# Latent attention heads: the sum of squares formed by two rounded products of ones

**Profiler page.** The page is one execution under the profiler, slowest core; times in us unless marked ns, Lnnn a source line. Parts: engine busy times, 40 slices in busy tenths (PEclk is TensorE's granted clock), DMA queues, the critical chain, the costliest instruction groups (busy, mean ns, idle before and its releaser), DMA issues.

```text
span 3960.1 us, 52969 instructions
## 1 busy us (share of the span) xinstructions
PE 3836.5 (97%) x21454; PEld 2918.0 (74%) x21454; DVE 2657.0 (67%) x3297; ACT 1913.0 (48%) x2724; POOL 581.6 (15%) x656
## 2 busy tenths in 40 slices
PE   8999999999999999999999879999999999999999
PEld 5776567787776567787753467888888888888887
DVE  4336966676336876644245572989889868898898
ACT  4226865423326765423346543544545654444454
POOL 0010111101010111201028851000000340000010
PEclk9999999999999999999999999999999999999999
DMA  4111000152110100021100011212111101111111
GB/s 184 52 46 35 13 1 1 66 215 92 62 46 24 24 1 1 33 101 70 55 33 1 4 44 44 74 54 75 43 54 64 54 33 54 65 53 54 64 54 64
DMA packets 56147, 208.31 MB, mean 53 GB/s; under 512 B 14560, under 2 KB 15200, under 8 KB 43872
## 3 DMA queue, kind: packets, MB, share of 16 engines
q1 hardware_dynamic: 41648, 150.25, 11.0%
q10 hardware_dynamic: 14256, 54.67, 3.8%
HBM read 188.12 MB, written 12.58 MB: 51 GB/s over the span
## 4 chain that ended last, share of the span: by engine, by line
PE 83%; DVE 9%; ACT 4%; issue 3%; POOL 1%; DMA 0%; ACTq 0%; DVEq 0%; POOLq 0%
PE ps L1645 30%; PE ps L945 15%; PE ps L1354 3%; PE ps L1179 3%; PE ps L1181 3%; PE ps L1180 3%; PE ps L1045 2%; PE ps L1310 2%; PE ps L1295 2%; PE ps L1407 2%; PE ps L1396 2%; PE ps L1325 1%; PE ps L1062 1%; PE ps L1011 1%; PE ps L1450 1%
## 5 line engine op out<-in xcount | busy, mean ns | idle before, releaser
L1645 PE MATMUL ps<-x_piece1hi,w_piece1hi 128*128 128x512 f32 x672 | 262.3, 390 | 0.2 <-DVE x_piece1lo L3376 0.2
L1645 PE MATMUL ps<-x_piece0hi,w_piece0hi 128*128 128x512 f32 x672 | 262.3, 390 | 0.0
L1645 PE MATMUL ps<-x_piece1hi,w_piece1lo 128*128 128x512 f32 x672 | 261.5, 389 | 0.0
L1645 PE MATMUL ps<-x_piece0hi,w_piece0lo 128*128 128x512 f32 x672 | 261.4, 389 | 0.0
L1645 PE MATMUL ps<-x_piece0lo,w_piece0hi 128*128 128x512 f32 x672 | 261.4, 389 | 0.0
L1645 PE MATMUL ps<-x_piece1lo,w_piece1hi 128*128 128x512 f32 x672 | 261.4, 389 | 0.0
L1645 PE MATMUL ps<-x_piece2hi,w_piece2lo 128*128 128x512 f32 x672 | 261.4, 389 | 0.0
L1645 PE MATMUL ps<-x_piece2hi,w_piece2hi 128*128 128x512 f32 x672 | 261.4, 389 | 0.0
L1645 PE MATMUL ps<-x_piece2lo,w_piece2hi 128*128 128x512 f32 x672 | 261.4, 389 | 0.0
L945 PE MATMUL ps<-n_hi_m,w_lo 128*128 128x512 f32 x608 | 238.3, 392 | 0.0
L2783 DVE TENSOR_REDUCE small<-ps 128x1 f32<-128x1024 f32 x128 | 154.7, 1215 | 29.7 <-PE ps L1354 29.6
(11 more groups left out here) (465 smaller groups left out, 10375.3 us busy)
## 6 DMA issues: line engine op xcount, KB each, us to landing
w<-in_wstream SPq DMA_DIRECT2D x87, 1024.0 KB, 4.9
arena<-in_wstream SPq DMA_DIRECT2D x40, 1024.0 KB, 5.0
arena<-in_wstream ACTq DMA_DIRECT2D x16, 1024.0 KB, 5.4
out<-h ACTq DMA_DIRECT2D x32, 256.0 KB, 2.2
h<-in_na_bias ACTq DMA_DIRECT2D x6, 1152.0 KB, 5.3
h<-in_xT SPq DMA_DIRECT2D x2, 2048.0 KB, 18.1
m<-in_wstream SPq DMA_DIRECT2D x4, 1024.0 KB, 17.7
h<-in_xT ACTq DMA_DIRECT2D x4, 1024.0 KB, 11.6
```

The lines of the kernel that those rows point to most:

```text
L1645: last = mm(dst[:, e, :], a_part[:, pair, k, f], b_part[:, k, :], start=(n in FRESH and half == 0 and k == 0 and t == 0), stop=(half == 1 ...
```

**Starting point.**

| what | before |
|---|---|
| time, median of 3 (lowest to highest) | 3961.98 us (3960.85 to 3965.31) |
| span of the profiled execution | 3960.1 us |
| TensorE busy / VectorE / ScalarE / GpSimd | 97% / 67% / 48% / 15% |
| chain that ended last: TensorE / VectorE / ScalarE / GpSimd | 83% / 9% / 4% / 1% |
| sums over rows (L1029), TensorE instructions | 96, two for each of 48 sums |
| TensorE idle just before L1029, waiting for GpSimd's L3673 | 6.9 us, 8 times |
| first and sixth of the sums ahead of attention, layer 0, start on TensorE | 531.30 us and 540.26 us |

**Task.**

```python
q = (rms_norm(c_q, q_lat_g) @ w_uq).reshape(B, S, MLA_HEADS, MLA_QK)        # S = 1024, 6 heads, 96 wide
kv = (rms_norm(c_kv, kv_lat_g) @ w_ukv).reshape(B, S, MLA_HEADS, MLA_NOPE + MLA_V)
k_nope, v_mla = kv[..., :MLA_NOPE], kv[..., MLA_NOPE:]
k = jnp.concatenate([k_nope, jnp.broadcast_to(k_pe[:, :, None, :], ...)], axis=-1)
q = rms_norm(q, mla_q_g)          # x * rsqrt(mean(x * x) + EPS) * g
k = rms_norm(k, mla_k_g)
# rope on the last 32 elements of each, then
o_mla = blocked_attention(q, k, v_mla, MLA_QK ** -0.5)
```

**Patch.** The 0/1 matrices are written once more in the rounded 4-byte type (fp32r) by VectorE at the start, and read as plain float32 through a view elsewhere. GpSimd's sum of the squares is followed by a copy to the rounded type (the high part) and a subtraction (the low part), each waiting for the one before it; the high part lies over the second part of the squares, and the low part over the sum. TensorE makes two rounded products, high and then low, that add up in PSUM, in place of the plain float32 product.

```diff
+        lt_sq_r = rounded_at("lt_sq_r", "h", KT * S, 4 * S, 2, 2, LAT_W)
...
+        mats_r = rounded_at("mats_r", "mats", 4 * P, 0, 3, P)
+        loaded = [mats[:, i, :] for i in range(3)]
+        ones_r, blk64_r, blk32_r = (mats_r[:, i, :] for i in range(3))
+        ones, blk64, blk32 = (x.bitcast(F32) for x in (ones_r, blk64_r, blk32_r))
...
                 pe.wait_ge(sems["lat_sum"], LAT_C * layer + p + 1)
-                mm(ps[:, bank, at:at + LAT_W], blk64, lt_sq[:, p % 2, 0, :], start=True, stop=True).then_inc(sems["lat_ss"], 1)
+                for i in range(2):
+                    last = mm(ps[:, bank, at:at + LAT_W], blk64_r, lt_sq_r[:, p % 2, 1 - i, :], start=(i == 0), stop=(i == 1))
+                last.then_inc(sems["lat_ss"], 1)
...
             dve.wait_ge(sems["v_link"], T.next("v_link"))
+            dve.wait_ge(sems["mats_in"], 32)
+            for x, y in zip((ones_r, blk64_r, blk32_r), loaded):
+                V.tensor_copy(x, y).then_inc(sems["v_link"], 1)
+                dve.wait_ge(sems["v_link"], T.next("v_link"))
             wide_c()
...
                     x = lt_sq[:, p % 2, 0, :]
                     other = pe_sq[:, quarter * LAT_W:quarter * LAT_W + LAT_W] if LAT_CHUNKS[p][1] else lt_sq[:, p % 2, 1, :]
-                    G.tensor_tensor(out=x, in0=x, in1=other, op=ALU.add).then_inc(sems["lat_sum"], 1)
+                    lo, hi = (lt_sq_r[:, p % 2, i, :] for i in range(2))
+                    G.tensor_tensor(out=x, in0=x, in1=other, op=ALU.add).then_inc(sems["p_link"], 1)
+                    pool.wait_ge(sems["p_link"], T.next("p_link"))
+                    G.tensor_copy(hi, x).then_inc(sems["p_link"], 1)
+                    pool.wait_ge(sems["p_link"], T.next("p_link"))
+                    G.tensor_tensor(out=lo, in0=x, in1=hi.bitcast(F32), op=ALU.subtract).then_inc(sems["lat_sum"], 1)
```

More of the change, by code:

```diff
@@ L544, in build @@
         psf = ps[:, :, :].rearrange("p b n -> p (b n)")
-        ones, blk64, blk32, ident = (mats[:, i, :] for i in range(4))
+        ident = mats[:, 3, :]
         shift, gate = mod[:, 0:KT], mod[:, 2 * KT:3 * KT]
```

**Outcome.** New time over old: 1.0115, so slower.

| what | before | after |
|---|---|---|
| time, median of 4 (lowest to highest) | 3961.41 us (3958.2 to 3965.31) | 4007.36 us (4002.87 to 4012.96) |
| ratio, 95% interval | | 1.0115 (1.0102 to 1.0129) |
| span of the profiled execution | 3960.1 us | 4004.9 us |
| TensorE / GpSimd busy | 3836.5 / 581.6 us | 3844.3 / 637.8 us |
| TensorE idle just before the sums over rows, released by GpSimd | 6.9 us, 8 times | 46.6 us, 46 times |

The kernel is 46 us slower, 1.2%, with the whole interval above one. GpSimd is busy 56 us longer, and TensorE, whose instructions are as many as before, waits for it at nearly every sum.

The account below looks back on a forecast made before the run. A closed chain of waits was taken to bound the latent-head stage, with TensorE nearly always busy. Query steps 21 us, key steps about 9, first sums 6 and copies under 1 made +36 us: 3997 us, range 3978 to 4012.

Parts of the forecast that it names:

- The products save 0.2 us each, at most 10 us: Latent-head stage, TensorE: two rounded products replace the plain one, saving 0.2 us in each of 48 sums, at most 10 us.
- GpSimd adds 1.3 us: Behind each GpSimd sum: subtraction 0.7 us, copy 0.4 us and links 0.2 us make TensorE 1.3 us later.
- No slack for query chunks, 0.55 us for key chunks: Steps in the latent-head stage: 20 query steps grow 1.05 us each, 21 us; 16 key steps 0.6 us each, about 9 us.
- The first six sums add 3 us per layer: Start of each layer's sums: 9 us from first to last become some 3 us longer, 6 us for both layers.
- The three copies on VectorE at the start: Kernel start: three tiny VectorE copies add under 1 us.
- The rival: Latent-head steps: TensorE's work bounds them, its queue absorbs the delay, 10 us saved remain, 3952 us; chance of faster 0.06.

**Why the prediction was right, and where ten microseconds were missing.**

3997 us was forecast, between 3978 and 4012, with slower as the clear favourite; 4007.36 us was measured against 3961.41 us, 46 us more where 36 were forecast. Sign and mechanism held. That the time lies inside the range is in part owed to the range's width: a term of 10 us was missing, and the rest of the kernel happened to run 4.7 us faster.

**The main cause, shown.** The wait for GpSimd sits in a closed chain: scores, maxima, exponentials, squares, GpSimd's sum, the product with ones, and the next step's scores in TensorE's order. A cast (0.47 us) and a subtraction (0.72 us), with 0.15 us of links, make the product's input 1.34 us later in each of 48 chunks, and 46 of the 48 products then waited for GpSimd, where 8 had before. With these two operations alone and TensorE's plain product kept, the kernel took 4017.85 us; with the rounded products alone and the two operations away, 3956.13 us, beside 3961.81 us for the kernel before. So the loss is GpSimd's delay, and the rounded products are a small gain. With only the cast behind the sum, an added delay of 0.55 us, it was 3973.41 us. GpSimd's work could also have cost time by slowing VectorE, which is busy 13 us longer (2657.0 to 2670.1 us); but the steps leave that no share: over the kernel with the rounded products alone, a query step grew by 1.31 us for a delay of 1.34 us.

**"The products save 0.2 us each, at most 10 us": right in size.** Steps with the rounded products alone are 8.68 and 7.67 us where they were 8.87 and 7.86 us. The working behind it was looser: two products of 256 columns were put at 0.24 us against 0.60 us, and 0.2 of these 0.36 us were entered without a reason. Between the product and the next scores only 0.12 us were won (0.53 to 0.41 us); the other 0.08 us lie between the product's weights and the product. Over both layers the gain is 9 us at most. The medians show 5.7 us without GpSimd's wait, with a ratio of 0.9992 whose interval (0.9982 to 1.0001) just reaches one, and 10.5 us with it (4017.85 to 4007.36 us).

**"GpSimd adds 1.3 us": right.** It was 1.34 us. The forecast took it from rates of wider instances of the same operations: a copy of 0.4 us (0.47 measured), a subtraction of 0.7 us (0.72) and links of 0.2 us (0.15), whose errors cancel.

**"No slack for query chunks, 0.55 us for key chunks": right, and tested.** Query steps grew by 1.12 us (8.87 to 9.99) where 1.05 was forecast, key steps by 0.67 us (7.86 to 8.53) where 0.6 was. With the cast alone, 0.55 us of added delay, a key step grew by 0.06 us over the rounded products alone and a query step by 0.50 us. Slack was read as the gap between GpSimd's end and the start of the product that it releases. That reading missed two query steps of each layer, in which the next scores waited 1.26 us for VectorE anyway: there (10.16 us before, 10.69 us after, at the full clock) the growth was 0.5 us.

**"The first six sums add 3 us per layer": too small, and the clock was missing.** From the first to the sixth addition of layer 0 it was 8.96 us before and 12.92 us after, 4.0 us more; from the sixth to the first addition inside attention 11.95 and 14.87 us, 2.9 us more, which holds the delay of the sixth sum itself. Together that is 6.9 us in layer 0 and 7.0 us in layer 1 (20.90 to 27.87 us). About 4 us of it are GpSimd's latency and ScalarE's waits; the rest is the step that the sum lacked altogether: **TensorE's clock.** The forecast took every TensorE duration as in the trace before. Ahead of attention TensorE has little to do but wait for these sums, and with the longer waits its granted clock was lower: 0.64 between 534 and 540 us and 0.69 between 544 and 549.5 us, where the kernel before has 1.00. The eight instructions that form a query chunk took 3.29 us in the first of these stretches, where they take 1.89 us at the full clock; equal work from the sixth product to the first scores took 5.57 us in place of 4.10 us, and 4.10 us again, at a granted clock of 1.00, when the six chunks ahead of attention alone went back to the plain sum.

The same happens in single steps of the loop. The second query chunk's step inside attention took 10.60 us in layer 1 in place of 7.74 us, 1.5 us beyond its delay. Another step, the 14th chunk's, took 12.2 us in both layers, where it is 10.68 us in layer 1 of the kernel with the six chunks put back; its stretch in layer 1, 1547 to 1560 us, has a granted clock of 0.87 in place of 1.00. Such stretches are not the change's alone: the kernel before has one as well, in layer 0, where the second query chunk's step took 9.24 us and 7.74 us in layer 1. In the two layers' stages the traces have 1 stretch at 1.2 GHz before, none with the rounded products alone, none with the cast alone, 3 with the six chunks put back, 6 with GpSimd's operations alone and 8 after: they come with the waits.

The sum over both layers, in round numbers: loop 31 us at the full clock (30 forecast), 8 us ahead of attention (6 forecast), 10 us of lowered clock (none forecast: eight stretches that cost about 1.5 us each, less the one before). Together these are the 49.5 us from the layers' first sums to their last steps. The rest of the kernel, 4.7 us faster in the profiled execution, is within what executions differ by.

The Trainium skill, "TensorE: Matmul & The Clock Gate", section "Part 1: The HAM clock gate (the "warmup" mystery)", says that the clock has two levels, 1.2 and 2.4 GHz, and that "the default state is throttled, and activity releases the throttle". The trace agrees as far as it goes: the halved stretch at the first scores comes after one in which TensorE mostly waited (busy 1.19 of 4 us). By that page the waits themselves make later work slower, a term with the right sign; its size comes from the rows alone.

**The three copies on VectorE at the start: nothing seen.** The first sum of layer 0 started at 528.76 us after and 530.43 us before.

**The rival** was that TensorE's own work bounds the steps, its queue absorbs the delay, and 10 us are won, 3952 us. It is refuted by the measured 4007.36 us, and by 46 waits of TensorE for GpSimd that sum to 46.6 us, where there were 8 of 6.9 us. What it says holds in part: a key step absorbed about 0.5 us of the delay, and with the delay taken away the time is 3956.13 us.

**Open.** What of the 10 us belongs to the clock rests on comparing steps of single traces, not on a kernel that holds the clock; and the total of the kernel with the six chunks put back (3999.47 us, 8 us under the kernel after) is too scattered to confirm their 14 us by itself. Why one execution has a stretch of lowered clock in a step and another of equal steps has none is not shown.

**What to carry to other kernels.**

An operation is not free because its engine is 15% busy: ask whether its result is awaited in the chain that closes each step. Read the slack as the gap between the end of the releaser and the start of what it releases, one kind of step at a time, and look one link further too: what comes next may be waiting for something else. In this kernel, to make a product 0.2 us shorter at the price of 1.34 us of latency on the engine that feeds it loses wherever the slack is under about 1.1 us. When a change makes TensorE wait longer in a stretch in which it already waits much, price a stretch of work behind it at the lower clock too.

**What had not been expected of the hardware.**

- Work behind longer waits of TensorE ran slower: eight transposes took 1.92 us in place of 1.05 us just after a stretch in which TensorE was busy for 1.19 of 4 us, at a mean granted clock of 0.69. With the waits shortened again they took 1.05 us, at 1.00.
- Executions of one kernel differ by their mean granted clock: the 18 of the kernel before run from 3954.49 us at 0.992 to 3966.25 us at 0.986. At one granted clock they agree better: at 0.986 the three of the kernel before are 3965.86, 3965.86 and 3966.25 us, four with the cast alone 3973.41 to 3975.88 us, and the one of the kernel after 4008.01 us.
